# First two blocks' late norms in halves, two conditioning sums later, and the first expert's gate products ahead of its up products

**Profiler page.** How to read it: one execution, slowest core, us unless ns; L and a number is a source line. 1 busy time by engine, 2 the same in 40 slices (tenths; PEclk the granted TensorE clock), 3 DMA queues, 4 the chain that set the end, 5 groups by cost and what they waited for, 6 DMA issues and landing times.

```text
span 1094.8 us, 19087 instructions
## 1 busy us (share of the span) xinstructions
PE 916.7 (84%) x8318; PEld 706.3 (65%) x8318; DVE 540.0 (49%) x1004; ACT 346.5 (32%) x678; POOL 76.4 (7%) x113
## 2 busy tenths in 40 slices
PE   5999999999999998999999988666667575667665
PEld 4686888489999887988989965333334333334332
DVE  2456588847888856798866643111212111211121
ACT  2431255236767534545553341000101000000001
POOL 3102710000000000231001000000000000000000
PEclk9999999989999999999999999888878888888888
DMA  9343472674653565786436989999999999999994
GB/s 331 133 141 133 151 269 80 231 230 154 200 185 120 222 223 211 235 246 217 133 128 231 429 325 427 429 429 429 428 430 426 430 429 429 427 429 429 429 429 184
DMA packets 76089, 316.69 MB, mean 289 GB/s; under 512 B 3983, under 2 KB 27824, under 8 KB 63456
## 3 DMA queue, kind: packets, MB, share of 16 engines
q1 hardware_dynamic: 71236, 302.24, 70.1%
q0 software_dynamic: 4624, 13.14, 4.0%
q10 hardware_dynamic: 140, 0.04, 0.0%
HBM read 312.24 MB, written 1.06 MB: 286 GB/s over the span
## 4 chain that ended last, share of the span: by engine, by line
PE 58%; DMA 27%; DVE 8%; ACT 3%; issue 2%; SPq 0%; POOL 0%; DVEq 0%; ACTq 0%
PE ps L461 56%; DMA w<-in_w_up 18%; DMA w<-in_w_gate 6%; DMA w<-in_w_down 2%; DVE sp L1812 2%; DMA w<-in_w_in 1%; DMA rot<-q 1%; PE ps L550 0%; PE ps L2625 0%; DVE acc L875 0%; ACT sp L1803 0%; ACT hts L2720 0%; ACT sd L2125 0%; PE ps L982 0%; PE ps L2057 0%
## 5 line engine op out<-in xcount | busy, mean ns | idle before, releaser
L461 PE MATMUL ps<-w,xg 128*32 128x256 f32 x2048 | 158.8, 474 | 108.0 <-DMA w<-in_w_up 84.9
L461 PE MATMUL ps<-hb,sp 128*128 128x256 f32 x1824 | 226.7, 285 | 0.0
L461 PEld LDWEIGHTS ps<-hb,sp 128*128 128x128 f32 x1824 | 220.8, 190 | 3.9 <-issue 2.8
L461 PEld LDWEIGHTS ps<-w,xg 128*32 128x32 f32 x2048 | 85.1, 131 | 180.1 <-issue 156.2
L1812 DVE TENSOR_TENSOR sp<-w,sp 128x1024 fp32r<-128x1024 f32 x122 | 144.3, 1220 | 39.6 <-ACT sp L1803 39.6
L1803 ACT ACTIVATE sp<-w 128x1024 fp32r<-128x1024 f32 x122 | 122.1, 1051 | 44.1 <-PE ps L461 44.1
L2784 DVE TENSOR_TENSOR cst<-ps,cst 64x256 f32<-64x256 f32 x32 | 13.7, 427 | 227.5 <-ACT cst L2716 227.5
L2716 ACT ACTIVATE cst<-ps 64x256 f32<-64x256 f32 x32 | 12.1, 378 | 328.1 <-PE ps L461 328.1
L2799 DVE TENSOR_TENSOR ost<-ps,cst 32x256 f32<-32x256 f32 x120 | 50.4, 420 | 100.1 <-PE ps L461 97.3
L461 PE MATMUL ps<-w,hts 128*32 128x256 f32 x1024 | 62.1, 382 | 13.9 <-ACT hts L2720 11.4
L461 PE MATMUL ps<-ht,w 128*128 128x256 f32 x256 | 62.9, 400 | 2.2 <-DMA w<-in_w_in 2.2
(11 more groups left out here) (398 smaller groups left out, 1150.9 us busy)
## 6 DMA issues: line engine op xcount, KB each, us to landing
w<-in_w_down SPq DMA_DIRECT2D x36, 2048.0 KB, 35.7
w<-in_w_gate SPq DMA_DIRECT2D x32, 2048.0 KB, 28.2
w<-in_w_up SPq DMA_DIRECT2D x32, 2048.0 KB, 32.5
w<-in_w_in SPq DMA_DIRECT2D x14, 2048.0 KB, 9.2
w<-in_w_up SPq DMA_DIRECT2D x22, 1024.0 KB, 7.7
w<-in_w_ada SPq DMA_DIRECT2D x8, 2048.0 KB, 9.1
w<-in_w_out SPq DMA_DIRECT2D x4, 2048.0 KB, 8.2
w<-in_w_ada POOLq DMA_DIRECT2D x8, 768.0 KB, 5.3
```

The costliest lines, as they stand in the source:

```text
L461: return q.eng.matmul(o, l, r, start=start, stop=stop, skip_group_check=True)
```

**Old kernel.**

| | us |
|---|---|
| timed runs | 1091.37, 1088.86, 1094.81 |
| median | 1091.37 |
| profiled execution | 1096.7 |
| its span | 1094.8 |
| TensorE busy | 916.7 |
| VectorE busy | 540.0 |
| ScalarE busy | 346.5 |

**Task.**

```python
x = x + jnp.concatenate([out_a, out_b, out_m], axis=-1) @ w_out[l]
x = x + conv_ffn(rms_norm(x, ffn_norm_g[l]), w_up[l], conv_w[l], conv_b[l], w_down[l])
...
mod = c_act @ w_ada[l] + b_ada[l]                       # 6 x 1024 values
h = rmsnorm(x, norm1_g[l]) * (1.0 + sc1) + sh1
proj = h @ w_in[l]                                      # 5120 columns
...
h2 = rmsnorm(x, norm2_g[l]) * (1.0 + sc2) + sh2
# router: best of 4 groups, best 2 of its 8 experts
hid = jax.nn.silu(lax.ragged_dot(xs, w_gate, sizes)) * lax.ragged_dot(xs, w_up, sizes)
out = lax.ragged_dot(hid, w_down, sizes)                # weighted and added per token
```

**Patch.**

- Norms 2 and 3 (before the up products, before the second block's projection) of the later tokens are taken in halves of 512 features: each half's square starts when its addition to x is done, the two sums are added on VectorE, the scaling is done in two instructions, and the first four transposes wait for the first only. The up products' first four feature tiles wait for the first half's low part, where they waited for both.
- In the second place VectorE adds the down result of the later tokens before the second low part of the earlier ones, splits weight half 34 in two pieces with the norm between them, and the first products of a weight half wait for its first piece only.
- Of the conditioning sums, the third and fourth stand behind the transposes of the later tokens, and the pair (6, 7) stands in the projection, before piece 4. Three pace products stand between the sums. GpSimd waits for the four sums before it clears the convolution's pads.
- The router gets three pace products before its ranking products and one behind them.
- The gathers run in the order 0, 4, 1, 5, 2, 6, 3, 7. The first expert makes its gate products alone, each bank row group holding the sum over half of the features, then its up products into bank 6; ScalarE copies one half sum, VectorE adds the other. The gate's slot is released after the gate products.
- A semaphore of the head norms is merged with another, and the counts that follow are raised by one.

```diff
@@ -446,6 +446,8 @@
                 return s["wo_mm"], 3 + name[1]
+            if name == ("ex", 0, 0):
+                return s["first"], 1
             return (s["m_dn"], name[1] + 1) if name[2] >= 2 else (s["m_gu"], name[1] + 1)
@@ -514,8 +519,33 @@
...
+        part_ss = sml(144, 4)
+        def later_squares_sc(q, n, src, rdy, junk):
+            q.wait_ge(s["nsc"], 4 * n + 2)
+            for z, sums in enumerate((part_ss[:, n:n + 1], nss[:, 2 * n + 1:2 * n + 2])):
+                q.wait_ge(*rdy[z])
+                t = q.eng.activation(junk[:, 512 * z:512 * z + 512], src[:, 1, 512 * z:512 * z + 512], ACT.Square, accum_out=sums)
+            t.then_inc(s["nsc"], 1)
+        def later_root_sc(q, n):
+            q.wait_ge(s["nve"], nve_of(n, 1) + 2)
+            q.eng.activation(nss[:, 2 * n + 1:2 * n + 2], nrr[:, 2 * n + 1:2 * n + 2], ACT.Sqrt, scale=1024.0).then_inc(s["nsc"], 1)
+        def later_norm_ve(q, n, src, dst):
+            e = q.eng
+            a, b = nss[:, 2 * n + 1:2 * n + 2], nrr[:, 2 * n + 1:2 * n + 2]
+            q.wait_ge(s["nsc"], 4 * n + 3)
+            e.tensor_scalar(b, a, part_ss[:, n:n + 1], 1024e-6, ADD, ADD).then_inc(s["nve"], 1)
+            q.wait_ge(s["nve"], nve_of(n, 1) + 1)
+            e.reciprocal(b, b).then_inc(s["nve"], 1)
+            q.wait_ge(s["nsc"], 4 * n + 4)
+            for z in range(2):
+                sl = slice(512 * z, 512 * z + 512)
+                e.tensor_scalar(v(dst, 2)[:, 1, sl], src[:, 1, sl], a, None, MUL).then_inc(s["nve"], 1)
@@ -542,8 +572,11 @@
             for h in hs:
-                q.wait_ge(s["nve"], 6 * n + (5 + h if n < 2 else 3 * h + 3))
                 for k in range(0, 8, 4):
+                    if n < 2:
+                        q.wait_ge(s["nve"], 6 * n + 5 + h)
+                    else:
+                        q.wait_ge(s["nve"], nve_of(n, h) + 3 + (k // 4 if h else 0))
                     b = FB[n][2 * h + k // 4]
@@ -1811,8 +1844,10 @@
-        def proj3(q, o, w, c0, act_p, k_n):
+        def proj3(q, o, w, c0, act_p, k_n, rdy=lambda k: ()):
             for k in range(k_n):
+                for sem, n in rdy(k):
+                    q.wait_ge(sem, n)
                 t = mm3(q, o, [p[:, k, c0:c0 + 128] for p in w], [a[:, k, :] for a in act_p], k == 0, k == k_n - 1)
@@ -1862,12 +1899,11 @@
         def up_pe(q):
-            q.wait_ge(s["nlo"], 4)
             for j in range(22):
...
                 for h in range(2):
-                    t = proj3(q, b[:, 256 * h:256 * h + 256], half_w(j), 128 * h, hp, 8)
+                    t = proj3(q, b[:, 256 * h:256 * h + 256], half_w(j), 128 * h, hp, 8, lambda k: [(s["nlo"], 3 + k // 4)])
                 t.then_inc(s["half_mm"], 1)
@@ -1959,11 +1995,14 @@
+        def mods6_ve(q):
+            q.wait_ge(s["ada_sum"], 7)
+            q.wait_ge(s["par2"], N_PAR2)
+            q.eng.tensor_tensor(modc[:, 16:24], psum[2][:, 0:8], pk[:, 8:16], ADD).then_inc(s["ada"], 1)
         def mods_ve(q):
-            q.wait_ge(s["ada_sum"], 7)
+            q.wait_ge(s["ada_sum"], 6)
             q.eng.tensor_tensor(modc[:, 0:16], psum[7][:, 0:16], col("b_ada_2", 0, 16), ADD).then_inc(s["ada"], 1)
-            q.wait_ge(s["par2"], N_PAR2)
-            q.eng.tensor_tensor(modc[:, 16:24], psum[7][:, 16:24], pk[:, 8:16], ADD).then_inc(s["ada"], 1)
             q.wait_ge(s["ada"], 3)
@@ -2028,10 +2067,14 @@
                     feat_pe(q, 3, xn2, ft3, hs=(1,))
+                if g == 4:
+                    adapair_pe(q, 6, take(q, 2)[:, 0:8])
+                    free[2] = [(s["ada"], 4)]
                 if h < 20:
                     j, b = 33 + h, psum[p_bank(h)]
+                    if part < 2:
+                        q.wait_ge(s["split"], 2 * j + 1 + part)
                     if part == 0:
-                        q.wait_ge(s["split"], 2 * j + 2)
                         take(q, p_bank(h))
@@ -2462,13 +2505,16 @@
             t.then_inc(s["rt_mm"], 1)
+            b = take(q, 4)
+            pace(q, 4, 3)
             q.wait_ge(s["rt_w"], 1)
-            b = take(q, 4)
             mm(q, b[:, 0:64], C["SU"], Aa.rearrange("p h n -> p (h n)"), True, False)
...
             mm(q, c[:, 0:32], ones, Aa[:, 1, :], False, True).then_inc(s["rt_mm"], 1)
+            take(q, 7)
+            pace(q, 7, 1)
             free[4], free[6] = [(s["m_P"], 1)], [(s["rt_w"], 3)]
@@ -2580,13 +2628,13 @@
                 o = bank(b)[:, 0:128]
-                m, k = n // 8, n % 8
+                m, k = n // 8, GK[n % 8]
                 q.wait_ge(s["m_P"], m + 1)
...
                 t.then_inc(s["m_g_mm"], 1)
-                fr[b] = [(s["m_xg_v" if k % 2 else "m_xg_a"], n // 2 + 1)]
+                fr[b] = [(s["m_xg_v" if n % 2 else "m_xg_a"], n // 2 + 1)]
@@ -2616,6 +2664,20 @@
                 fr[b] = [(s["m_hh"], e_ + 1)]
+            def first_gate_up():
+                for z in range(2):
+                    ch, o = table["ex", 0, z], bank(4 + 2 * z)
+                    q.wait_ge(*ch.tok)
+                    for k in range(4):
+                        q.wait_ge(s["m_xg_a"], k + 1)
+                        q.wait_ge(s["m_xg_v"], k + 1)
+                        for j in range(4):
+                            kj = 4 * (j // 2) + k
+                            w = v(ch.ap, 8)[:, kj, :].rearrange("p (n z c) -> p z n c", z=2, c=2)[:, j % 2, :, :]
+                            t = mm(q, o[32 * j:32 * j + 32, 0:256], xgv[0][:, kj, 0:32], w, k == 0, k == 3)
+                    t.then_inc(s["m_gu" if z else "first"], 1)
+                fr[4] = fr[6] = [(s["m_hh"], 1)]
@@ -2712,15 +2777,27 @@
                 q.wait_ge(s["m_gu"], e_ + 1)
-                q.wait_ge(s["m_hh"], e_ - 1)
+                q.wait_ge(s["m_hh"], 1 if first and e_ == 1 else e_ - 1)
                 e.activation(sgl[i], psum[4 + e_ % 2][0:64, 0:256], ACT.Silu).then_inc(s["m_sg"], 1)
+            def first_gate_up():
+                q.wait_ge(s["first"], 1)
+                e.activation(sgl[0], psum[4][64:128, 0:256], ACT.Copy).then_inc(s["first"], 1)
+                q.wait_ge(s["first"], 3)
+                e.activation(sgl[0], sgl[0], ACT.Silu).then_inc(s["m_sg"], 1)
+                q.wait_ge(s["m_gu"], 1)
+                e.activation(sgl[1], psum[6][64:128, 0:256], ACT.Copy).then_inc(s["first"], 1)
...
@@ -2782,11 +2859,22 @@
                 e.tensor_tensor(hh[i], psum[4 + e_ % 2][64:128, 0:256], sgl[i], MUL).then_inc(s["m_hh"], 1)
+            def first_gate_up():
+                q.wait_ge(s["first"], 2)
+                e.tensor_tensor(sgl[0], psum[4][0:64, 0:256], sgl[0], ADD).then_inc(s["first"], 1)
+                q.wait_ge(s["first"], 4)
+                e.tensor_tensor(sgl[1], psum[6][0:64, 0:256], sgl[1], ADD).then_inc(s["first"], 1)
+                q.wait_ge(s["first"], 5)
+                q.wait_ge(s["m_sg"], 1)
+                e.tensor_tensor(hh[0], sgl[0], sgl[1], MUL).then_inc(s["m_hh"], 1)
...
@@ -2962,7 +3050,8 @@
             split_sc(q, 1)
-            norm_sc(q, 2, x, rdy2, psum_all[:, 2048:3072], (1,))
+            later_squares_sc(q, 2, x, [(s["x1"], 3), (s["x1"], 4)], psum_all[:, 2048:3072])
+            later_root_sc(q, 2)
             hi_sc(q, 2, ht2, hb, "ft2", 1, (1,))
@@ -2972,8 +3061,9 @@
             fshift_sc(q, 3, ht2, mods[:, 0:8], modc[:, 0:8], hb, (0,))
+            later_squares_sc(q, 3, x, [(s["x_ffn"], 3), (s["x_ffn"], 4)], psum_all[:, 1024:2048])
             split_sc(q, 34, (1,))
-            norm_sc(q, 3, x, rdy3, psum_all[:, 1024:2048], (1,))
+            later_root_sc(q, 3)
             fshift_sc(q, 3, ht2, mods[:, 0:8], modc[:, 0:8], hb, (1,))
@@ -3037,7 +3127,7 @@
             wout_ve(q, 1)
-            norm_ve(q, 2, x, xn1, hs=(1,))
+            later_norm_ve(q, 2, x, xn1)
             feat_ve(q, 2, ht2, col("ffn_norm_g", 0, 8), "ft2", hb, (1,))
@@ -3048,11 +3138,12 @@
             q.wait_ge(s["md"], 1)
-            fshift_ve(q, 3, ht2, mods[:, 0:8], modc[:, 0:8], hb, (0,))
-            xffn_ve(q, 1)
-            split_ve(q, 34)
-            norm_ve(q, 3, x, xn2, hs=(1,))
+            fshift_ve(q, 3, ht2, mods[:, 0:8], modc[:, 0:8], hb, (0,), lambda: xffn_ve(q, 1))
+            split_ve(q, 34, (0,))
+            later_norm_ve(q, 3, x, xn2)
+            split_ve(q, 34, (1,))
             fshift_ve(q, 3, ht2, mods[:, 0:8], modc[:, 0:8], hb, (1,))
+            mods6_ve(q)
             split_ve(q, 35)
@@ -3140,12 +3232,16 @@
                     feat_pe(q, 2, xn1, ft2, hs=(0,))
+            take(q, 6)
             take(q, 7)
-            for i in range(4):
+            for i in range(2):
                 adasum_pe(q, i, psum[7][:, 4 * i:4 * i + 4])
+                pace(q, 6, 1)
             feat_pe(q, 2, xn1, ft2, hs=(1,))
-            adapair_pe(q, 6, psum[7][:, 16:24])
-            free[7] = [(s["ada"], 4)]
+            adasum_pe(q, 2, psum[7][:, 8:12])
+            pace(q, 6, 1)
+            adasum_pe(q, 3, psum[7][:, 12:16])
+            free[7] = [(s["ada"], 3)]
             up_pe(q)
```

53 lines of the change are left out of this document (33 added, 20 removed).

**Outcome.** Change in run time: -0.77%.

The changed kernel takes 1085.52 us in the median of 17 runs (1081.56 to 1089.50); the kernel before took 1094.67 us in 17 runs beside it (1088.86 to 1096.80). The ratio is 0.9923, with a 95% interval of 0.9909 to 0.9937: 8.4 us less, between 6.9 and 10.0. The forecast was 1081.1 us from a median of 1091.37 and a sum of 10.35 us. 3.3 of the 4.4 us between forecast and time are the yardstick (the kernel before stood at 1091.37 in three runs and at 1094.67 in seventeen), the rest is the sum, a little too large. The time by itself would not have told the forecast from its first rival: 1085.52 us stands outside the forecast's own range (1078.5 to 1083.5) and next to the 1085.0 of the clock rival. With the ratio on the forecast's yardstick it is 1083.0 (0.9923 * 1091.37), inside that range. What decides between them is the trace.

The account below looks back on a forecast made before the run. TensorE was taken to bound 236 to 416 us, DMA of expert weights 656 to 1080 us. Gains of 4.7 + 2.3 + 3.35 = 10.35 us from 1091.4 gave 1081.1 us; own range 1078.5 to 1083.5.

Parts of the forecast that it names:

- second place: 422 to 445 us, later tokens before the next projection: no wait for the split, pair mostly hidden; 2.3 us.
- first rival: Before the up products the clock falls despite paces; gain there 0.8 instead of 4.7 us; chance 0.20.
- clock rival: Before the up products the clock falls despite paces; gain there 0.8 instead of 4.7 us, time 1085.0; chance 0.20.
- First place: 227 to 241 us, later tokens: up products start 2.55 us sooner, a clock kept up gives 2.15; 4.7 us.
- Third place: 636 to 661 us, router and first expert: first load into the weight stream's hole issued 3.75 us sooner; 3.35 us gained.
- second hole: Expert weight stream: third load waits for the first down product, 10.1 us behind the first release; 0.4 us lost.
- rival that swallows: The 7.0 us gained before 594 us are lost to a transfer on the way; time 1088.0; chance 0.11.
- late down product: First expert: first down product comes later than 10 us behind the release; with 2 us, time 1083; chance 0.07.
- rotations: Query and key rotations: small transfers land late beside 2 MB loads; +14 us, time 1095; chance 0.05.

Follow-up runs that it names:

- e3: Changed kernel without the three pace products between the conditioning sums; ratio 0.9966 to the kernel before, median 1090.57 us.
- e6: Changed kernel with squares and scalings of 1024 features in one instruction again, paces kept; ratio 0.9979 to the kernel before, median 1092.78 us.
- e7: Changed kernel with the pair of sums back in front of the up products; ratio 0.9940 to the kernel before, median 1090.00 us.
- e1: Changed kernel with router and first expert as in the kernel before; ratio 0.9931 to the kernel before, median 1087.87 us.
- e4: Changed kernel without the four pace products in the router; ratio 0.9910 to the kernel before, median 1086.13 us.
- e5: Changed kernel with the first expert's gate slot released only after its up products; ratio 0.9906 to the kernel before, median 1086.23 us.
- e8: Changed kernel with the first expert's down products ahead of the second expert's gate and up products; ratios 0.9889 and 0.9895 to the kernel before.
- run 48: Not a follow-up run or kernel: the words say that 48 product records in an unbroken row take 6.04 us.
- e2: Kernel before with only the router and first-expert edits put in; ratio 0.9978 to the kernel before, median 1093.90 us.

**Why the prediction was right, point by point.**

**First place, 4.7 us: right.** Measured 2.73 ahead of the up products and 2.16 in them, 4.9 together; 2.55 and 2.15 were forecast. The first part is not the order's alone. In the kernel before the transposes and the pair stand at half clock, 1.95 and 3.41 us, where the changed kernel shows 1.09 and, at its second place, 1.85. The transposes of before:

```profile
231.05 1.95 PE L550 MATMUL ps<-cst,xn 128*128 128x128 f32 x8
```

e3, e6 and e7 each take one support away (the paces, the short wait, the short run of sums), and in each the clock falls again and 2.7 to 5.3 us are lost in A and B of their profiles; by the ratios 4.7, 6.1 and 1.9. What is left of the 4.9 us is 2.1 in e3, nothing in e7 and less than nothing (-0.4) in e6. So the three edits hold one thing together, none has a price of its own, and most of what the place gains is the clock. That the first part came out so near has luck in it: a sum of 8 records takes 0.81 us from start to start and not 0.96, a pace 0.52 and not 0.44, and TensorE waits about 0.25 us for the halves, where no wait was forecast; these errors cancel.

**The rival of the clock (0.20) fell.** The window from 227 to 235.3 us shows 1.00, though the eight transposes and 32 records of one column fill most of the 5.98 us ahead of the up products. The page of the Trainium skill "TensorE: Matmul & The Clock Gate", section "Part 4: PE-mode transpose", has it that transposes don't count as activity for the fast clock; with paces on both sides of them the clock stayed up in every profile with the changed kernel's first place (the changed kernel twice, e1, e4, e5, and the three of e8), and where it fell (e3, e6, e7) there was a wait or a long run of one-column sums as well. These runs show that the rule, if it holds, did not decide here; they have no stretch of transposes alone to test it.

**Second place, 2.3 us: too small, measured 3.4.** The mis-sized term is the pair of sums with the pieces behind it. I took 1.69 us for a piece, the duration of a row of 12, which holds the tail of the last record; in a run 48 records take 6.04 us, 1.51 us for twelve. And I let the pair cost 0.65 us net; it is wholly hidden, as e7 shows (C the same with and without it). The forecast also took the 2.74 us of the third piece back to 1.69 without saying why they were 2.74; it was the half clock (0.50 from 432.0 to 435.4 us), which slowed the transposes behind it as well. The upper bound, 2.9, had been set with the pair hidden and the pieces still too long.

**Third place, 3.35 us: mechanism right, too large.** The gathers gained 1.6 us (forecast 1.35), the first load came 2.96 us sooner behind the residual products in the profiled execution and 4.0 in the second one (forecast 3.75), the third came 9.98 us behind it (forecast 10.1), and the second hole is about 0.7 us larger than before (0.8 against 0.1 of deficit; forecast 0.4). That the gathers' gain comes from the paces is not shown: without any paces they took 3.84 us too in e1, e4 and e8 without router paces, so this term may have come true by the luck of where the clock fell. What was wrong is that the paces are hidden: they are when the clock is up at the residual products, and cost 1.1 us when it is not. Also the early release was taken to be worth nearly all of its 1.9 us; e5's profile shows 0.1 by G and 1.1 by the deficit, and its time no difference. Timed alone, the third place gives 2.4 us (e2).

**The rival that swallows (0.11) fell:** e1 alone, whose edits all lie before 594 us, is 7.5 us faster at the end. **The late down product (0.07)** did not come: 9.98 us, not 12. **The rotations (0.05)** did not either; the views of their tile in the changed kernel, beside the earlier trace rows:

```profile
  DVE rot L2216: 4.8, 2
...
DMA to landing us min/median/max: 1.8/4.8/6.8
```

**The sum** of 10.35 us stands just above the interval of 6.9 to 10.0: one term 1.1 too small, one 1 to 1.5 too large, and the stretches of the profile pair that looked better than forecast (12.6 us) hold 2.5 us of scatter.

**What to carry to other kernels.**

Where a run of tiny products feeds a long dense stretch, read the granted clock behind it. A half clock is paid by whatever stands in it, dense products included, and here it was most of what the first place gained and half of what the second did. A wait of TensorE can cost twice, once by its length and once by the half clock behind it (1.8 and 1.7 us at the second place). Price each support (pace products, shorter waits, shorter runs) by taking it away alone, since they only work together. And in a stream that hangs on released slots, an earlier first release can be lost again in part at a later one that does not move with it (0.7 of 1.8 us by the deficit here): look at the third one before moving the first.

**What the runs showed that I had not expected.**

**Two rates of TensorE at full clock.** In the 90 us of up products from 240 us on, a profile with the clock at 1.00 throughout has 760 or 761 records, or 752 or 753. Windows of the changed kernel run again, and of e8 without router paces:

```profile
240.00:330.00 90.00, 90.00 (x761) 90.00 (x760) 72.38 (x103) 64.20 (x94) 0.80 (x1) 1.00 0.56 177
```

```profile
240.00:330.00 90.00, 90.00 (x752) 90.00 (x752) 70.18 (x101) 61.98 (x90) 0.77 (x1) 1.00 0.55 179
```

Three of thirteen profiles (e1, e8, e8 without router paces) have the lower rate, and B is 1.4 us longer in them (178.59 against 177.18; the 178.56 of e3 is its half clock). The edits have nothing to do with it: the same kernel e8 has both.

**The clock falls at different places from run to run.** The first sum started at 225.8 us in one execution of the changed kernel (half clock once before it, at 17.5 us) and at 228.9 us in another (three times, at 17.4, 68.6 and 194.9 us). Around the fall at 68.6 us the second execution loses 1.7 us on the first, around that at 194.9 us 1.1; about 1 us lies before 32 us. These 3 us are of the size of most terms above, so one pair of profiles can prove where time lies, but not how much of it a change brings.
